# Sample tokens' outputs from fp16 halves of the new state

### What does this kernel compute?

```python
S_new = (jnp.exp(bl[..., 0, :])[..., None] * S
         + jnp.einsum('bhsd,bhsv->bhdv', kb * jnp.exp(bl - b), vb))
# o_t = S_t^T q_t
...
o = _rmsnorm(o, g_head).reshape(B, T, D_HGRN) * jax.nn.silu(g_raw.astype(jnp.float32))
```

### What does the change do?

The new state of one head (8 samples, 128x1024) is copied to fp16 by ScalarE, and VectorE subtracts that copy from it into a second fp16 tile. The queries, times 64, are split into two fp16 halves for four heads at a time. TensorE then forms each product with two fp16 matmuls: the high half of the state with both halves of the query (two columns), and its low half with the high half of the query (one column, added to the first). VectorE adds the two columns. There is one job for each head (block numbers r = 6 and 8), in place of one for each pair (r = 6), with the halves made at r = 5 and 7 in one shared pair of fp16 tiles. SAMPLE_AT moves for pairs 1 and 3. The load of the next state waits for the low half in place of the job. The factor 64 goes into the EPS of the norm that follows.

```diff
-SAMPLE_AT = (26, 36, 50, 62)
+SAMPLE_AT = (26, 38, 50, 61)
...
-        elif _r == 6:
-            JOBS += [(f"os_{_p}", "dve")]
+        elif _r in (6, 8):
+            JOBS += [(f"os_{2 * _p + _r // 2 - 3}", "dve")]
...
+        s16 = sb("s16", [P, 2, NSAMP, P], F16)
+        q16 = sb("q16", [P, HEADS, NSAMP, 2], F16)
...
                 if p + 1 < PAIRS:
-                    pool.wait_ge(job_done, job_value(f"os_{p}"))
                     for h in (2 * p + 2, 2 * p + 3):
+                        pool.wait_ge(s_lo_ready, h - 1)
                         pool.wait_ge(state_out[h % 2], 16 * (p + 1))
                         load_state(h)
...
+                elif r in (5, 7):
+                    h = 2 * p + (r - 5) // 2
+                    act.wait_ge(drained["dve"], drain_of(f"ou_{p}_3")[1])
+                    if h:
+                        wait_job(f"os_{h - 1}")
+                    nc.scalar.activation(s16[:, 0], state[:, h % 2], ACT.Copy).then_inc(s_hi_ready, 1)
...
+                q_s = q_all[:, hs, SEQ:TOK]
+                link(ts(q16[:, hs, :, 0], q_s, Q_UP, None, ALU.mult))
+                stt(q16[:, hs, :, 1], q_s, Q_UP, q16[:, hs, :, 0], ALU.mult, ALU.subtract).then_inc(q16_ready, 1)
...
-                elif r == 6:
-                    wait_job(f"os_{p}")
-                    drain(nc.vector.tensor_copy(o_smp[:, 2 * p:2 * p + 2, :],
-                                                bank(f"os_{p}")[:, 0:16].rearrange("p (h b) -> p h b", h=2)), f"os_{p}")
+                elif r in (5, 7):
+                    h = 2 * p + (r - 5) // 2
+                    dve.wait_ge(s_hi_ready, h + 1)
+                    tt(s16[:, 1], state[:, h % 2], s16[:, 0], ALU.subtract).then_inc(s_lo_ready, 1)
+                elif r in (6, 8):
+                    h = 2 * p + r // 2 - 3
+                    wait_job(f"os_{h}")
+                    parts = bank(f"os_{h}")[:, 0:2 * NSAMP].rearrange("p (b s) -> p b s", s=2)
+                    link(nc.vector.tensor_copy(o_smp[:, h, :], parts[:, :, 1]))
+                    drain(tt(o_smp[:, h, :], o_smp[:, h, :], parts[:, :, 0], ALU.add), f"os_{h}")
...
-                elif r == 6:
-                    out = job(f"os_{p}")
-                    pe.wait_ge(drained["dve"], drain_of(f"ou_{p}_3")[1])
-                    for h in range(2):
-                        for b in range(NSAMP):
-                            n = h * NSAMP + b
-                            last = mm(out[:, n:n + 1], state[:, h, b, :], q_all[:, 2 * p + h, SEQ + b:SEQ + b + 1],
-                                      start=True, stop=True)
+                elif r in (6, 8):
+                    h = 2 * p + r // 2 - 3
+                    out = job(f"os_{h}")
+                    pe.wait_ge(q16_ready, p // 2 + 1)
+                    pe.wait_ge(s_lo_ready, h + 1)
+                    for b in range(NSAMP):
+                        mm(out[:, 2 * b:2 * b + 2], s16[:, 0, b, :], q16[:, h, b, 0:2], start=True, stop=False)
+                        last = mm(out[:, 2 * b:2 * b + 1], s16[:, 1, b, :], q16[:, h, b, 0:1], start=False, stop=True)
                     last.then_inc(job_done, 1)
```

More of the change, by code:

```diff
@@ L46 @@
 QSCALE = DK ** -0.5
+Q_UP = 64.0
 VEC_ROWS = (("g_mix", KT), ("g_ffn", KT), ("g_ple", KT), ("g_final", KT),
@@ L307, in build @@
         n_hi_ready, n_ready = sem("n_hi_ready"), sem("n_ready")
+        q16_ready, s_hi_ready, s_lo_ready = sem("q16_ready"), sem("s_hi_ready"), sem("s_lo_ready")
         lev_ready, tot_ready, zero_ready = sem("lev_ready"), sem("tot_ready"), sem("zero_ready")
@@ L615, in _ @@
                     act.wait_ge(pd_ready, 1)
-                    wait_job(f"os_{PAIRS - 1}")
+                    wait_job(f"os_{HEADS - 1}")
                     nc.scalar.activation(pd_hi, pd_all, ACT.Copy, scale=NSCALE).then_inc(pd_hi_ready, 1)
@@ L1011, in _ @@
                 if b == 69:
-                    dve.wait_ge(drained["dve"], drain_of(f"os_{PAIRS - 1}")[1])
+                    dve.wait_ge(drained["dve"], drain_of(f"os_{HEADS - 1}")[1])
                     tt(o_sq[:], o_smp[:], o_smp[:], ALU.mult).then_inc(osq_ready, 1)
@@ L1018, in _ @@
                     wait_job("oss")
-                    link(drain(ts(o_ms[:], bank("oss")[:, 0:64].rearrange("p (h b) -> p h b", b=NSAMP), 1.0 / P, EPS,
+                    link(drain(ts(o_ms[:], bank("oss")[:, 0:64].rearrange("p (h b) -> p h b", b=NSAMP), 1.0 / P,
+                                  EPS * Q_UP * Q_UP,
                                   ALU.mult, ALU.add), "oss"))
```

### What did one profiled run look like?

How to read it: one execution, slowest core, us unless ns; L and a number is a source line. 1 busy time by engine, 2 the same in 40 slices (tenths; PEclk the granted TensorE clock), 3 DMA queues, 4 the chain that set the end, 5 groups by cost and what they waited for, 6 DMA issues and landing times.

```text
span 1267.3 us, 27660 instructions
## 1 busy us (share of the span) xinstructions
PE 1225.1 (97%) x10755; PEld 1058.6 (84%) x10755; DVE 770.3 (61%) x1125; ACT 597.1 (47%) x752; POOL 27.7 (2%) x41
## 2 busy tenths in 40 slices
PE   5999999999999999999999999999999999999995
PEld 3888889887788878888888888888888888888884
DVE  4577556657466775656565665555574655555685
ACT  5543433343645665545555555555443434343432
POOL 2100110100000000000000000000000000000000
PEclk9999999899999999999999999999999999999997
DMA  5764664655274566565657575756564646565531
GB/s 191 237 208 135 216 190 135 198 149 164 84 260 166 171 191 207 181 217 164 219 168 224 159 225 164 218 179 210 188 212 154 232 148 216 173 210 200 180 133 69
DMA packets 166146, 232.80 MB, mean 184 GB/s; under 512 B 10154, under 2 KB 102545, under 8 KB 165824
## 3 DMA queue, kind: packets, MB, share of 16 engines
q1 hardware_dynamic: 161856, 221.35, 53.7%
q0 software_dynamic: 3024, 10.09, 2.7%
q10 hardware_dynamic: 1216, 0.66, 0.2%
HBM read 225.08 MB, written 7.43 MB: 183 GB/s over the span
## 4 chain that ended last, share of the span: by engine, by line
PE 90%; DVE 5%; ACT 2%; DMA 1%; issue 1%; DVEq 0%; ACTq 0%; SPq 0%
PE acc L1229 28%; PE acc L1230 28%; PE acc L1231 28%; PE wrk L1327 2%; DVE lo L718 1%; PE wrk L1401 1%; PE wrk L1247 1%; ACT hi L474 1%; DMA raw<-in_w_out_dram 0%; ACT big L511 0%; DMA raw<-in_w_gate_up_dram 0%; DVE hid L1139 0%; PE wrk L1248 0%; DVE nrm L1095 0%; PE wrk L1311 0%
## 5 line engine op out<-in xcount | busy, mean ns | idle before, releaser
L718 DVE SCALAR_TENSOR_TENSOR lo<-raw,hi 128x1024 f16<-128x1024 f32 x414 | 498.0, 1222 | 250.1 <-ACT hi L474 246.3
L1229 PE MATMUL acc<-nrm,hi 128*128 128x264 f16 x2304 | 640.6, 278 | 5.1 <-DVE tg L1101 3.1
L1230 PE MATMUL acc<-nrm,hi 128*128 128x264 f16 x2304 | 640.5, 278 | 0.0
L1231 PE MATMUL acc<-nrm,lo 128*128 128x264 f16 x2304 | 640.3, 278 | 0.0
L474 ACT ACTIVATE hi<-raw 128x1024 f16<-128x1024 f32 x414 | 423.4, 1052 | 345.9 <-DMA raw<-in_w_gate_up_dram 108.5
L1229 PEld LDWEIGHTS acc<-nrm,hi 128*128 128x128 f16 x2304 | 227.9, 99 | 42.1 <-DVE tg L1101 3.4
L1231 PEld LDWEIGHTS acc<-nrm,lo 128*128 128x128 f16 x2304 | 226.6, 98 | 35.3
L1230 PEld LDWEIGHTS acc<-nrm,hi 128*128 128x128 f16 x2304 | 226.5, 98 | 34.4
L1229 PE MATMUL acc<-big,hi 128*128 128x264 f16 x720 | 199.0, 276 | 3.1 <-DVE mix L1044 1.6
L1231 PE MATMUL acc<-big,lo 128*128 128x264 f16 x720 | 199.0, 276 | 0.0
L1230 PE MATMUL acc<-big,hi 128*128 128x264 f16 x720 | 199.0, 276 | 0.0
(11 more groups left out here) (242 smaller groups left out, 700.7 us busy)
## 6 DMA issues: line engine op xcount, KB each, us to landing
raw<-in_w_gate_up_dram SPq DMA_DIRECT2D x352, 256.0 KB, 3.8
raw<-in_w_down_dram SPq DMA_DIRECT2D x88, 512.0 KB, 4.6
raw<-in_w_in_dram SPq DMA_DIRECT2D x80, 512.0 KB, 4.5
raw<-in_w_out_dram SPq DMA_DIRECT2D x32, 512.0 KB, 4.5
raw<-in_w_ple_gate_dram SPq DMA_DIRECT2D x32, 512.0 KB, 4.7
state<-in_state_hgrn_dram POOLq DMA_DIRECT2D x8, 512.0 KB, 7.1
out_new_hgrn_sample_dram<-state POOLq DMA_DIRECT2D x8, 512.0 KB, 5.3
xe<-in_x_prompt_dram SPq DMA_DIRECT2D x2, 1024.0 KB, 7.0
```

What stands on the lines that cost most here:

```text
L718: stt(lo[:, st.hl_slot(j), :], raw[:, st.raw_slot(j), :], WSCALE, hi[:, st.hl_slot(j), :], ALU.mult, ALU.subtract).then_inc(lo_done, 1)
L1229: mm(out, wh, x_hi[:, kt, :], start=first, stop=False)
L1230: mm(out, wh, x_lo[:, kt, :], start=False, stop=False)
L1231: last = mm(out, wl, x_hi[:, kt, :], start=False, stop=final)
```

### How fast was the old version?

| | |
|---|---|
| time, median of 3 | 1271.38 us (1269.99 to 1274.53) |
| profiled execution: own time, span | 1269.26 us, 1267.3 us |
| TensorE (PE) busy | 1225.1 us (97%) |
| VectorE (DVE) busy | 770.3 us (61%) |
| ScalarE (ACT) busy | 597.1 us (47%) |
| chain of waits, by engine | PE 90%, DVE 5%, ACT 2% |

### What did the forecast say?

TensorE was taken to bound the input stage; 20 us of waits against 15 us gained made 5 us slower, plus 1 us for a lower clock: 1277 us, range 1268 to 1286.

### Did it help?

New time over old: 1.0103, so slower.

The changed kernel took 1286.09 us (median; 1285.29 to 1286.29), the kernel before 1272.95 us beside it. The ratio is 1.0103, 95% interval 1.0078 to 1.0128: slower by 13.1 us, clear of the interval though only 1%. The profiled executions took 1286.01 us (span 1284.2 us) and 1269.26 us.

What follows compares the result with a forecast made beforehand.

Steps and rivals of the forecast that it cites:

- TensorE bounds, and waits for the halves outweigh what is saved: Input stage, 100 to 300 us: TensorE always busy; 20 us of new waits against 15 us saved; slower given 0.60.
- 20 us of waiting: TensorE's waits: 4.6 us pair 0, 3.9 pair 2, 0.8 second heads, 2.8 pair 1, 8 pair 3.
- The pairs with a group's eviction: Pairs 0 and 2, copies in blocks 31 and 55, after evicting tiles: TensorE idle 4.6 and 3.9 us.
- The products get 8.3 us cheaper: Samples' products on TensorE: 3.46 to 4.17 us a pair falls to 1.8, 8.3 us less over four pairs.
- The price of 0.056 us: Samples' products: cost put on each small fp16 matmul; the forecast counted eight of them at 0.45 us.
- The 6.7 us lost at half rate come back, and idling costs 1 us: Weight matmuls behind three pairs run at 0.22 instead of 0.11 us: 6.7 us regained; 1 us added for lower clock.
- a price of up to 2.6 us for an idle stretch: TensorE's idle stretches of 4 us may lower the granted clock, up to 2.6 us each; only 1 us added.
- The rival, the cost of the added work on ScalarE and VectorE: Rival in the follow-up runs: the added copies and subtractions cost the time, 1282 us or more with halves unused; no chance given.

### Why the direction was right and the size wrong

The main cause: TensorE, which bounds this kernel, comes to the samples' products before VectorE has made the low half of the state. It sits idle 17.9 us for these halves, all its waiting grows from 2.4 to 22.2 us, and behind these waits its clock falls to half. With the same number of small matmuls and the same ScalarE and VectorE work but no wait for the halves, the kernel took 1259.2 us, 0.9917 of the kernel before, where the change is at 1.0103 of it. The complete change with its products two or three blocks behind the start of the halves, in place of one, and with the last pair two blocks earlier took 1259.5 us.

- **"TensorE bounds, and waits for the halves outweigh what is saved": right.** The forecast followed ScalarE's and VectorE's steps for each pair and gave 20 us of waiting. The profile has 17.9 us of idle time for the halves; with a wait of 0.8 us for a state update and what counting from start to start adds, all waiting grew by 19.8 us. The pairs with a group's eviction were foreseen closely (4.6 us against 4.59, 3.9 against 3.99). The closeness of the sum is in part luck: the second pair waits 3.7 us in place of 2.8, the last one 5.2 in place of 8 (2.24 and 2.93).
- **"The products get 8.3 us cheaper": too small.** They went from 15.6 to 3.3 us, 12.3 us less. The price of 0.056 us was that of fp16 transposes with 128 columns; with one or two columns the matmuls start 0.025 to 0.027 us apart. The Trainium skill (TensorE: Matmul & The Clock Gate, "Wait — 56ns, not 53.3ns?") gives about 25 ns as the least from start to start, however few the columns; the trace agrees, with 25 to 27 ns.
- **"The 6.7 us lost at half rate come back, and idling costs 1 us": this step failed.** The forecast took the slow stretches away with the fp32 one-column jobs and left the new waits nearly free, although it named a price of up to 2.6 us for an idle stretch. The first half of the step holds: with the fp32 jobs gone and no wait for the halves, only 1.9 us were lost. The second half is the mistake. Against that kernel the change lost 9.9 us more in weight matmuls (11.8 against 1.9) and 1.6 us more in the buffer sums (3.4 against 1.8): 11.5 us, where 1 us had been put. Against the kernel before, weight matmuls lost 11.8 us at half rate in place of 7.0, and the other jobs grew by 1.9 us (unrounded). With 0.5 us in the rest, this term is 7.2 us longer, not 5.7 us shorter: a miss of 12.9 us. The cheaper products take 4.0 us off it, the waits 0.2 us; what is left is the distance from 6 us (the forecast's terms before rounding) to the 14.7 us of the traces. So two errors of opposite sign met, and the time came out nearer to the forecast than its worst term.
- **What lowers the clock.** With the waits kept and each job cut from 16 small matmuls to 2, the half-rate loss stayed (11.0 us). With the 16 small matmuls kept and the waits gone, TensorE ran at clock 1.00 through the places of the first three pairs, and lost 1.9 us, most of it behind the one long wait that remained. So it is the waiting and not the small fp16 matmuls. The Trainium skill (TensorE: Matmul & The Clock Gate, "HAM oscillation — how this bites in real kernels") describes the same: waits for data between runs of matmuls put the array back to 1.2 GHz, and the next matmuls run slowly. The traces agree: 0.22 us between weight matmuls behind the waits of 4.59 and 3.99 us, 0.11 ahead of them. Slow stretches also follow the waits of 2.10, 2.24 and 2.93 us, and none follows that of 1.57 us. For a wait of some 2 us it isn't sure: behind the one of 2.2 us for `o_tok` the kernel before kept 0.11 us and the changed kernel had 0.22. What decides this, no run shows.
- **The rival, the cost of the added work on ScalarE and VectorE:** 16 operations of about 1.0 and 1.2 us. Added to the kernel before with nobody on TensorE waiting for them, they cost 4.7 us (ratio 1.0035, 1.0022 to 1.0048), mostly seen as more half-rate time (10.6 us in place of 7.0). With the fp16 products they did not keep the kernel from 1259 us. They can't be the 13 us. Nor can the moved start blocks of two pairs: the kernel without the wait has them too.
- **Why removing the wait did not bring still more:** VectorE is full around the last pair. It squares the samples' outputs late, and TensorE waits 5.6 us for that (3.3 us where the products stand later), where the kernel before waited for it not at all.

The time of the change was thus the sum of a real gain and two losses that both stem from one placement: one block, about 2.7 us of TensorE, between the start of the halves and their use. For two of the four pairs that block began with the eviction of a finished group, and ScalarE and VectorE had to follow TensorE's last matmul before they came to the halves. What made half-rate time grow from 7.0 to 10.6 us where only the unused halves were added stays open.

### What carries over to other kernels?

When work moves off the bounding engine, chain the helpers' steps at each place and put the consumer behind the last of them: here one or two more blocks of distance, and an earlier last pair, turned 13 us of loss into a 10 us gain with nearly the same instructions. Price a wait of several microseconds of TensorE twice, as the wait and as the half-rate stretch behind it; here, against the kernel without the wait for the halves, 13.3 us more of waiting brought 11.5 us more at half rate. Before a slow stretch is booked as a gain, ask whether the new schedule has idle time in the same place.

### What was not expected of the hardware?

- fp16 matmuls with 128x128 weights and one or two columns start 25 to 27 ns apart, although each weight load is shown with about 95 ns; 32 fp32 passes with one column took 3.46 us, 108 ns each. A product as two fp16 matmuls cost about 0.05 us, as one fp32 matmul 0.22 us in the first pair and 0.24 us over all four.
- TensorE was found at 1.2 GHz behind two quite different things: jobs of fp32 one-column matmuls without any idle time (clock 0.84 between 220 and 240 us in the kernel before, with TensorE busy for all 20 us; such a stretch followed three of its four jobs, not the first) and idle stretches (0.83 between 240 and 260 us in the changed kernel). None of eight jobs of 16 fp16 one- and two-column matmuls that waited for nothing had such a stretch right behind it; the one in that kernel follows a wait of 5.6 us.
